# A trunk layer with a chunked recurrence: GpSimd solves 16x16 diagonal blocks on 80 partitions, and TensorE's triangular inverse has two levels in place of three

### What does this kernel compute?

```python
def step(S, xs):
    r_t, w_t, k_t, v_t, a_t, b_t = xs
    sa = jnp.einsum('bhvk,bhk->bhv', S, a_t)
    S = S * w_t[:, :, None, :] + sa[..., None] * b_t[:, :, None, :] + v_t[..., None] * k_t[:, :, None, :]
    return S, jnp.einsum('bhvk,bhk->bhv', S, r_t)
```

### What does the change do?

The diagonal blocks become 16x16. They lie one to a partition, 2 heads x 10 chunks x 4 blocks, on 80 partitions, where each partition held 10 chunks' 8x8 blocks of one place before. The elimination has 14 steps (28 instructions) in place of 6 (12). The joining levels are 3 and 4 (16 to 32, 32 to 64). The DRAM layout of the matrices and of the returned blocks changes with it, the return to `comp` is two transfers in place of one, and `plan` is laid out anew: turn0, turn1 and the last scores stand elsewhere, and the four level-2 jobs are gone. The constants lose the mask of the dropped level.

```diff
@@ -268,23 +268,20 @@
...
-    for i in (3, 4):
-        n = 2 ** i
-        for rows in groups:
-            m = join[rows, i, :].rearrange("p (b n) -> p b n", n=n)
-            ch.link(nc.gpsimd.affine_select(out=m, in_=m, compare_op=ALU.is_ge, fill=0.0, base=0,
-                                            pattern=[[-n, hb // n], [0, n]], channel_multiplier=1))
-            ch.link(nc.gpsimd.affine_select(out=m, in_=m, compare_op=ALU.is_ge, fill=0.0, base=n - 1,
-                                            pattern=[[n, hb // n], [0, n]], channel_multiplier=-1))
-    ch.link(nc.gpsimd.tensor_scalar(kept[:, 0, 0, :], join[:, 3, :], 1.0, None, ALU.mult))
-    for i in (3, 4):
-        ch.link(nc.gpsimd.tensor_tensor(join[:, i, :], join[:, i + 1, :], join[:, i, :], ALU.subtract))
+    n = hb // 2
+    for rows in groups:
+        m = join[rows, 4, :].rearrange("p (b n) -> p b n", n=n)
+        ch.link(nc.gpsimd.affine_select(out=m, in_=m, compare_op=ALU.is_ge, fill=0.0, base=0,
+                                        pattern=[[-n, hb // n], [0, n]], channel_multiplier=1))
+        ch.link(nc.gpsimd.affine_select(out=m, in_=m, compare_op=ALU.is_ge, fill=0.0, base=n - 1,
+                                        pattern=[[n, hb // n], [0, n]], channel_multiplier=-1))
+    ch.link(nc.gpsimd.tensor_scalar(kept[:, 0, 0, :], join[:, 4, :], 1.0, None, ALU.mult))
+    ch.link(nc.gpsimd.tensor_tensor(join[:, 4, :], join[:, 5, :], join[:, 4, :], ALU.subtract))
-    for i in (3, 4):
-        for h in range(2):
-            ch.link(nc.gpsimd.tensor_scalar(kept[:, i, h, :], join[:, i, :], half[:, h:h + 1], None, ALU.mult))
+    for h in range(2):
+        ch.link(nc.gpsimd.tensor_scalar(kept[:, 4, h, :], join[:, 4, :], half[:, h:h + 1], None, ALU.mult))
@@ -1137,11 +1134,12 @@
     NU = 2 * NPAIR
     NS, NQ = 4, 5
     HB, BC = CK // 2, NCK // 2
-    SB = 8
-    FIRST_LV, LAST_LV = 2, 4
+    SB = 16
+    NBK, STRIDE = 2 * NCK * CK // SB, SB * CK + SB
+    FIRST_LV, LAST_LV = 3, 4
     LEVELS = range(FIRST_LV, LAST_LV + 1)
     STEPS = 2 * (SB - 2)
-    MOVED, ZEROS = 5 * 16, NT * 16
+    MOVED, ZEROS = 6 * 16, NT * 16
     HALF = T // 2
     ORDER = [list(range(NCK)), list(range(NCP))[::-1] + list(range(NCP, NCK))[::-1]]
     HEADS = (slice(0, DH), slice(DH, P))
@@ -1158,9 +1156,9 @@
         vt = [("vt", b, u) if now and u % 2 == 0 else None for b in range(2)]
         lv = {(kind, b, n): (kind, b, n, u - 1) if 1 <= u <= NU else None for kind in ("x", "d") for b in range(2) for n in LEVELS}
         turn0, turn1 = ("turn0", "turn1") if 1 <= u <= NU else (None, None)
-        items = [w0, a0, w1, a1, s0, "slot", "scan", sc[0], "slot", sc[1], "slot", sc[2], turn0, "slot", sc[3], turn1, "slot", lv["x", 0, 2], sc[4], "slot", lv["x", 1, 2], "slot", "removal",
-                 lv["d", 0, 2], bk[0], "slot", lv["d", 1, 2], "slot", "exp_in", lv["x", 0, 3], bk[1], "slot", lv["x", 1, 3], "exp_inv", "slot", "pad_b", lv["d", 0, 3], bk[2], "slot", "half0",
-                 lv["d", 1, 3], "exp_ex", "slot", "half1", "pad_k", lv["x", 0, 4], vt[0], "slot", "decay", lv["x", 1, 4], "slot", "far", lv["d", 0, 4], vt[1], "slot", "pad_a", lv["d", 1, 4], "slot", "slot"]
+        items = [w0, a0, w1, a1, s0, "slot", "scan", sc[0], "slot", sc[1], "slot", sc[2], "slot", sc[3], turn0, "slot", sc[4], turn1, "slot", "slot", "removal",
+                 lv["x", 0, 3], bk[0], "slot", lv["x", 1, 3], "slot", "exp_in", "slot", lv["d", 0, 3], bk[1], "slot", "half0", lv["d", 1, 3], "exp_inv", "slot", "half1", "pad_b", bk[2], "slot",
+                 "exp_ex", lv["x", 0, 4], "slot", "pad_k", lv["x", 1, 4], vt[0], "slot", "decay", "slot", "far", lv["d", 0, 4], vt[1], "slot", "pad_a", lv["d", 1, 4], "slot", "slot"]
         return kept_items(u, items)
 
     def kept_items(u, items):
@@ -1228,7 +1226,7 @@
         bktok = sb("bktok", [P, NS, 2 * NCK, DH])
         vtok = sb("vtok", [P, 3, NCK, DH])
         sc = sb("sc", [P, NS, NCK, 2, 2 * CK])
-        blk, prod, comp = sb("blk", [2 * SB, 81 * SB]), sb("prod", [2 * SB, 12 * NCK]), sb("comp", [P, NCK, SB])
+        blk, prod, comp = sb("blk", [NBK, SB * SB + SB]), sb("prod", [NBK, SB * SB // 4]), sb("comp", [P, NCK, SB])
         tt, tm, xm = sb("tt", [P, NCK, HB]), sb("tm", [P, NCK, HB]), sb("xm", [P, NCK, CK])
         near, far = sb("near", [P, NCK, CK]), sb("far", [P, NCK, CK])
         tw = sb("tw", [P, NS, NCK, CK])
@@ -1292,17 +1290,20 @@
                 sp.wait_ge(dve_ev, RANK[G["sc", NCK // 2 - 1, u]])
                 sp.wait_ge(moved, ZEROS + MOVED * u)
                 for h in range(2):
-                    sp.dma_start(lb_d[h, 0:CK * NCK * CK].rearrange("(s c t) -> s c t", s=CK, t=CK), sc[HEADS[h], u % NS, :, 0, 0:CK]).then_inc(moved, 16)
+                    dst = lb_d[h].rearrange("(c y) -> c y", c=NCK)[:, 0:CK * CK].rearrange("c (s t) -> s c t", t=CK)
+                    sp.dma_start(dst, sc[HEADS[h], u % NS, :, 0, 0:CK]).then_inc(moved, 16)
                 sp.wait_ge(moved, ZEROS + MOVED * u + 32)
-                src = lb_d.rearrange("h (b x) -> (h b) x", b=SB)[:, 0:SB * NCK * CK].rearrange("g (n t) -> g n t", t=CK)
-                sp.dma_start(blk[:, 0:SB * NCK * SB].rearrange("g (n k) -> g n k", k=SB), src[:, :, 0:SB]).then_inc(moved, 16)
+                src = lb_d.rearrange("h (b y) -> (h b) y", y=STRIDE)[:, 0:SB * CK].rearrange("n (i t) -> n i t", t=CK)
+                sp.dma_start(blk[:, 0:SB * SB].rearrange("n (i k) -> n i k", k=SB), src[:, :, 0:SB]).then_inc(moved, 16)
 
             def blocks_back(u):
 
                 sp.wait_ge(tinit, MADE + (STEPS + 3) * u + STEPS + 1)
-                sp.dma_start(tb_d, blk[:, 0:SB * NCK * SB]).then_inc(moved, 16)
+                sp.dma_start(tb_d, blk[:, 0:SB * SB]).then_inc(moved, 16)
                 sp.wait_ge(moved, ZEROS + MOVED * u + 64)
-                sp.dma_start(comp[:].rearrange("p c k -> p (c k)"), tb_d.rearrange("g (i x) -> (g i) x", i=SB)).then_inc(moved, 16)
+                for h in range(2):
+                    src = tb_d[h * NBK // 2:(h + 1) * NBK // 2, :].rearrange("(c b) (i k) -> (b i) c k", c=NCK, k=SB)
+                    sp.dma_start(comp[HEADS[h]], src).then_inc(moved, 16)
 
             for rows in HEADS:
                 sp.dma_start(eye[rows, :], ident_d[rows, rows]).then_inc(once_in, 16)
@@ -1378,20 +1379,20 @@
 
             def solve(v):
 
-                t = blk[:, 0:SB * NCK * SB].rearrange("g (i c k) -> g i c k", c=NCK, k=SB)
+                t = blk[:, 0:SB * SB].rearrange("n (i k) -> n i k", k=SB)
                 n = MADE + (STEPS + 3) * v
                 pool.wait_ge(moved, ZEROS + MOVED * v + 48)
                 for s in range(SB - 2):
                     j = s + 1 if v % 2 else SB - 2 - s
                     rows, cols = (slice(j + 1, SB), slice(0, j)) if v % 2 else (slice(0, j), slice(j + 1, SB))
-                    shape = [2 * SB, SB - 1 - j if v % 2 else j, NCK, j if v % 2 else SB - 1 - j]
-                    part = prod[:, 0:shape[1] * NCK * shape[3]].rearrange("g (i c k) -> g i c k", c=NCK, k=shape[3])
+                    shape = [NBK, SB - 1 - j if v % 2 else j, j if v % 2 else SB - 1 - j]
+                    part = prod[:, 0:shape[1] * shape[2]].rearrange("n (i k) -> n i k", k=shape[2])
                     if s:
                         pool.wait_ge(tinit, n + 2 * s)
-                    nc.gpsimd.tensor_tensor(part, t[:, rows, :, j:j + 1].to_broadcast(shape), t[:, j:j + 1, :, cols].to_broadcast(shape), ALU.mult).then_inc(tinit, 1)
+                    nc.gpsimd.tensor_tensor(part, t[:, rows, j:j + 1].to_broadcast(shape), t[:, j:j + 1, cols].to_broadcast(shape), ALU.mult).then_inc(tinit, 1)
                     pool.wait_ge(tinit, n + 2 * s + 1)
-                    nc.gpsimd.tensor_tensor(t[:, rows, :, cols], t[:, rows, :, cols], part, ALU.add).then_inc(tinit, 1)
-                nc.gpsimd.memset(blk[:].rearrange("g (i x) -> g i x", x=NCK * SB + 1)[:, :, 0:NCK * SB:SB], 1.0).then_inc(tinit, 1)
+                    nc.gpsimd.tensor_tensor(t[:, rows, cols], t[:, rows, cols], part, ALU.add).then_inc(tinit, 1)
+                nc.gpsimd.memset(blk[:].rearrange("n (i x) -> n i x", x=SB + 1)[:, :, 0:1], 1.0).then_inc(tinit, 1)
 
             def place(v):
 
@@ -1465,7 +1466,7 @@
                 before = [JOBS[g - R]] if g >= R else []
                 if kind == "x":
                     lv = key[2]
-                    pe.wait_ge(turned, 6 * u + 2 * (lv - FIRST_LV) + b + 1)
+                    pe.wait_ge(turned, 4 * u + 2 * (lv - FIRST_LV) + b + 1)
                 elif kind == "d":
                     before.append(("x", b, key[2], u))
                 emptied(before)
@@ -1497,7 +1498,7 @@
                             mm = heads(bank[:, (2 * i + j) * P:(2 * i + j + 1) * P], bk[:, u % 2, j * NCK + c, :],
                                        aq[:, u % NQ, c].rearrange("p i t -> p (i t)"), True, True)
                 else:
-                    if kind == "x" and key[2] != LAST_LV - 1:
```

(3 more changed lines are left out.)

### What does the profiler show before the change?

How to read it: one execution, slowest core, us unless ns; L and a number is a source line. 1 busy time by engine, 2 the same in 40 slices (tenths; PEclk the granted TensorE clock), 3 DMA queues, 4 the chain that set the end, 5 groups by cost and what they waited for, 6 DMA issues and landing times. The chain is left out here.

```text
span 2943.8 us, 60987 instructions
## 1 busy us (share of the span) xinstructions
PE 2691.4 (91%) x26020; PEld 1538.1 (52%) x26020; DVE 1306.2 (44%) x2324; ACT 558.2 (19%) x1552; POOL 485.5 (16%) x654
## 2 busy tenths in 40 slices
PE   5699989999979599999889999999999999999996
PEld 1367767666657589998744444333333333333332
DVE  1667576676626466665323114422233232222333
ACT  2100011022005355555422111100000000000002
POOL 0104000000015466675131000000000000000000
PEclk8899999999989789999989999999999999999998
DMA  9567555544627312211098878899999999999999
GB/s 408 223 211 212 191 171 196 215 179 179 220 63 154 134 40 48 68 49 45 21 355 339 306 291 341 314 400 403 403 403 404 404 399 394 401 404 405 405 413 353
DMA packets 263749, 777.50 MB, mean 264 GB/s; under 512 B 99986, under 2 KB 161065, under 8 KB 195329
## 3 DMA queue, kind: packets, MB, share of 16 engines
q1 hardware_dynamic: 251216, 712.63, 64.2%
q0 software_dynamic: 11968, 61.92, 7.0%
q10 hardware_dynamic: 368, 0.10, 0.0%
HBM read 707.81 MB, written 66.77 MB: 263 GB/s over the span
## 5 line engine op out<-in xcount | busy, mean ns | idle before, releaser
L2276 PE MATMUL oe_ps<-experts_ring,tail_arena 128*32 128x512 f32 x4096 | 500.2, 603 | 43.2 <-DMA experts_ring<-in_w_up 43.1
L620 DVE SCALAR_TENSOR_TENSOR pj_macc<-pj_mring,head_cond_t,pj_macc 128x1024 f32<-128x1024 f32 x240 | 297.0, 1278 | 186.5 <-DMA pj_mring<-in_w_ada 186.5
L2276 PEld LDWEIGHTS oe_ps<-experts_ring,tail_arena 128*32 128x32 f32 x4096 | 150.7, 111 | 341.2 <-issue 340.1
L732 PE MATMUL pj_ps<-head_hT,head_ring_in 128*128 128x320 f32 x1104 | 312.1, 436 | 6.6 <-DVE head_hT L593 4.2
L2309 PE MATMUL oe_ps<-experts_ring,oe_hidt 128*32 128x512 f32 x2880 | 312.0, 592 | 0.0
L2284 PE MATMUL oe_ps<-experts_ring,tail_arena 128*32 128x512 f32 x2048 | 272.2, 598 | 0.0
L732 PEld LDWEIGHTS pj_ps<-head_hT,head_ring_in 128*128 128x128 f32 x1104 | 210.8, 191 | 96.0 <-DVE head_hT L593 6.6
L2648 DVE SCALAR_TENSOR_TENSOR oe_hid_s<-oe_hid_s,oe_gcol_s,oe_ps 128x512 f32<-128x512 f32 x16 | 12.0, 747 | 534.6 <-ACT oe_hid_s L2490 534.6
L2381 PE MATMUL oe_ps<-experts_ring,tail_arena 128*128 128x512 f32 x480 | 220.8, 609 | 17.4 <-DMA experts_ring<-in_w_out 12.9
L732 PE MATMUL pj_ps<-pj_t,pj_s 128*128 128x320 f32 x736 | 210.3, 439 | 7.0 <-DVE pj_t L599 7.0
L2309 PEld LDWEIGHTS oe_ps<-experts_ring,oe_hidt 128*32 128x32 f32 x2880 | 108.0, 110 | 201.0 <-issue 201.0
(11 more groups left out here) (414 smaller groups left out, 3952.7 us busy)
## 6 DMA issues: line engine op xcount, KB each, us to landing
experts_ring<-in_w_gate SPq DMA_DIRECT2D x128, 1024.0 KB, 23.9
experts_ring<-in_w_up SPq DMA_DIRECT2D x128, 1024.0 KB, 26.2
experts_ring<-in_w_down SPq DMA_DIRECT2D x128, 1024.0 KB, 22.6
experts_ring<-in_w_out SPq DMA_DIRECT2D x68, 1024.0 KB, 7.3
pj_mring<-in_w_ada SPq DMA_DIRECT2D x64, 1024.0 KB, 9.7
head_ring_in<-in_w_in SPq DMA_DIRECT2D x23, 2048.0 KB, 8.5
ada_ring<-in_w_ada SPq DMA_DIRECT2D x16, 2048.0 KB, 19.5
scratch_z<-pj_stage POOLq DMA_DIRECT2D x19, 640.0 KB, 8.0
```

Source lines behind the costliest of these rows:

```text
L620: a = nc.vector.scalar_tensor_tensor(acc, w, scalar, acc, ALU.mult, ALU.add)
L732: mm = pe.matmul(bank(name, b)[:, 0:TH], a[:, k, :], h[:, k, :], start=(k == 0), stop=(k == KH - 1))
L2276: pe.matmul(ps[32 * i:32 * i + 32, bank, :], xe[:, k, GROUPS[i % 2]], w[:, kk * DE + 512 * (i // 2):kk * DE + 512 * (i // 2) + 512], start ...
```

### How long did it take before?

| what | value |
|---|---|
| median of 3 runs | 2950.79 us (2949.8 to 2956.48) |
| profiled execution | 2945.5 us, span 2943.8 us |
| mean granted TensorE clock | 0.958 |
| busy in the span | PE 2691.4 us (91%), DVE 1306.2 (44%), ACT 558.2 (19%), POOL 485.5 (16%) |
| busy in 1200 to 1250 us | PE 48.06, DVE 29.93, ACT 27.53, POOL 31.96 of 50, granted clock 1.00 |
| busy in 1450 to 1500 us | PE 27.75, DVE 6.71, ACT 11.83, POOL 10.50 of 50, granted clock 0.66 |
| POOL waits for DMA rw_blk<-scratch_lb, 1100 to 1400 us | 18.3 us, 11 times |
| POOL rw_tt<-rw_comp (`place`), 1100 to 1400 us | 23 instructions, mean 1096 ns |

### What did the forecast say?

TensorE, 95% busy, was taken to bound the steady stretch by a thin margin over latency loops; with the loops then at about 26 us, a unit takes 26.3 us, 1 us less over some 14 units: 2937 us, between 2912 and 2963.

### Did it help?

Run time went up by 0.79%.

The changed kernel takes 2973.39 us (median of 4 runs, 2967.17 to 2982.15) beside 2950.3 us (2945.63 to 2956.48) for the kernel before: ratio 1.0079, 95% interval 1.0046 to 1.0112. It is slower by about 23 us. The profiled execution has a span of 2980.4 us, 36.6 us above that of before.

A forecast was written before the change was run, and what follows sets the result against it.

The forecast's parts named there:

- The size of the solve: GpSimd's elimination: dependent instructions rise from 12 to 28, adding 4 to 5 us, so about 7 us becomes 11 to 12.
- TensorE's saving: Four TensorE jobs per unit go; a level is worth about 3.1 us a unit, TensorE alone allowing about 24.4 us.
- the 5.4 us a unit that GpSimd waited for the exponential: GpSimd's wait, 59.4 us in 11 units, taken as the slack that pays for the longer solve.
- GpSimd's loop: Solve, blocks back through DRAM, place, front, scaled_r, next solve on GpSimd: claimed to close at 25 to 26.4 us.
- the front: GpSimd's five instructions between place and scaled_r in its loop, put at 5.6 us.
- the blocks' return: Solved blocks back through DRAM: about 3.4 us before, put at some 4.2 us with short pieces.
- The way named for the slower side: Short solve instructions cost 0.45 us beside VectorE: solve 14 us, loop 29 us, kernel 2972 us; slower had chance 0.25.

### Why was the prediction wrong?

The forecast was 2937 us with 0.60 for faster; measured were 2973 us, slower by 0.8%.

- **The main cause: GpSimd's solve became 4.2 us longer a unit (6.8 to 11.0 us), and most of such a lengthening goes into the time of every unit.** With 12 of the 28 elimination instructions, the other steps left out of the computation and everything else as changed, the solve took 4.6 us, the unit 25.1 us and the kernel 2931.6 us, 42 us less. Lengthened alone, the kernel before is slow: 16 more instructions made its solve 5.1 us longer, its unit 3.9 us longer (30.5 for 26.6), and it took 3013.4 us. At that rate (3.9 / 5.1 = 0.76) the 4.2 us are worth about 3.2 us a unit; the measured growth is 1.6 us, so the dropped level and the rest of the change gave back about 1.6 us. That split is an estimate across two kernels.

- **The size of the solve was right.** The forecast was 11 to 12 us, from a fixed part per instruction and an unchanged sum of elements. The short instructions have a median of 0.26 to 0.27 us, against 0.43 us before for the products.

- **TensorE's saving was right in its work and wrong in its worth.** A level was counted as 3.1 us a unit, which would let TensorE alone make a unit in 24.4 us. The matmuls of that level did go, 80 of 240 a unit, but TensorE's busy time fell only from 26.0 to 25.1 us a unit, part of it at the lower clock, while the unit grew from 27.4 to 29.1 us (ten middle units of each trace). It waits for others, and what it no longer does is mostly idle time. Even with the short solve it was busy for 23.9 us of a unit of 26.0 us.

- **The step that failed: the 5.4 us a unit that GpSimd waited for the exponential were taken as slack that would pay for a longer solve.** They paid for a part only. The exponential stands in ScalarE's static order, between steps that hang on TensorE and VectorE, and these hang on the end of the solve. With the longer solve in the kernel before, GpSimd still waited 4.6 us a unit for the exponential while the unit grew by 3.9 us. In the changed kernel the wait fell to 2.2 us a unit, so 3.2 us were taken up, and the unit grew all the same. With 2.4 us of GpSimd's work a unit moved to VectorE there, the total wait in 300 us rose from 19.3 to 48.6 us and the kernel took 2977.7 us: the time freed turned into waiting. No run gave the exponential another place in ScalarE's order, so that this order is the link is read from the list and the traces.

- **GpSimd's loop was summed along its own work, with no wait in it, at 25 to 26.4 us, and the unit was put at 26.3.** The terms as given add up to 24.5 to 25.5 us only. On the measure that the forecast used, memsets between 1100 and 1400 us, the unit is 29.0 us. The loop, as means over the units of that stretch (us, from the timeline; the front's 6.5 us hold 0.6 us of waiting for loads):

| GpSimd's loop | forecast | before | changed |
|---|---|---|---|
| end of solve to `place` | 4.2 | 4.0 | 5.5 |
| `place` | 2.2 | 2.2 | 1.0 |
| front | 5.6 | 5.7 | 6.5 |
| wait for the exponential | none | 5.4 | 2.2 |
| scaled_r | 1.5 | 1.5 | 1.5 |
| up to the solve, mostly waiting for the blocks | none | 1.7 | 1.3 |
| solve | 11 to 12 | 6.9 | 11.0 |
| unit | 26.3 | 27.4 | 29.0 |

So the two waits that were put at nothing are some 3.4 us, the blocks' return was 1.3 us longer than its term, and the front 0.9 us. In the first unit the return needed 4.7 us from the end of the solve to `place`, where the kernel before needed 3.4, and later units 4.9 to 6.6. This longer return belongs to the new layout, and no run took it away by itself.

- **Left out too were the edges by which the end of the solve holds the other engines at the head of a line.** VectorE's line starts with the scan, which waits for a shift that GpSimd does behind the solve (53.6 us of waiting in 300, for 24.3 before, up to 8.7 us at a time), and TensorE waited up to 3.4 us for the own half, also behind it.

- **No single edge was found that carries the loss.** With the shift moved to VectorE the median stayed at 2973.4 us (unit 27.6 in the trace). With the own half ahead of the solve it rose to 2984.2. With the two instructions that make kd and the shift both moved it was 2966.6 (unit 27.3), still above before. How the 1.6 us divide among these edges, the longer return and the lower clock was not settled.

- **The way named for the slower side gave the right time (2972 us) by luck.** It supposed 0.45 us for each short instruction, a solve of 14 us and a loop of 29 us. The instructions cost what the forecast itself had supposed, and with a solve of 14 us the other terms make 27.5 us, not 29. The unit of 29.0 us came from the waits, with a solve of 11.0 us.

### What carries over to other kernels?

In a software pipeline with a static order on every engine, an idle wait is slack only if what it waits for does not itself move with the work to be lengthened; follow the releaser back until the chain either ends in the bounding engine or returns to the start. A dependent chain on a slow engine costs by its instruction count: 28 instructions on the same 560 elements per operation took 11.0 us where 12 took 6.8. Lengthening the suspect in the old kernel by dummy instructions, before the change is built, would have shown the price: 0.76 us of time a unit for each us of solve.

### What was not expected of the hardware?

- **GpSimd slows beside some of VectorE's work.** In the kernel before, the two halves of `place` took 2.19 us while the scan ran on VectorE and 1.00 us in the first unit, where the scan had ended; one short product in the changed kernel's solve took 0.92 us beside a two-input VectorE instruction, its neighbour of the same form 0.29. Timeline of the kernel before, around 1234 us, and of the changed kernel, around 1214 us:

```profile
1234.15 2.19 POOL L1404 TENSOR_TENSOR rw_tt<-rw_comp,mixers_kept 128x160 f32<-128x160 f32 x2
1234.22 1.80 DVE L1701 TENSOR_TENSOR_SCAN rw_cs<-mixers_reset,rw_sg 128x640 f32<-128x640 f32 x1 [2.33 <-POOL rw_sg L1346]
```

```profile
1213.75 0.29 POOL L1394 TENSOR_TENSOR rw_blk<-rw_blk,rw_prod 80x56 f32<-80x56 f32 x1
1214.08 0.82 DVE L1719 SCALAR_TENSOR_TENSOR rw_aq<-rw_kk,rw_e_ex 128x640 f32<-128x640 f32 x1
1214.12 0.92 POOL L1392 TENSOR_TENSOR rw_prod<-rw_blk 80x56 f32<-80x56 f32 x1
```

  The Trainium skill, "GPSIMD Engine Reference", section "Key points", says that GpSimd shares its SBUF interfaces with VectorE and contends with VectorE instructions that have two SBUF inputs; by that rule, these rows agree, as the VectorE instruction at 1214.08 reads rw_kk and rw_e_ex, both in SBUF, and the scan at 1234.22 mixers_reset and rw_sg.

- **The number of partitions did not matter to GpSimd, the count of instructions did.** A product of 14 elements took 0.21 us and one of 56 elements 0.29 us on 80 partitions; before, the shortest one, 60 elements on 16 partitions, took 0.29 us.

- **The clock fell with the starving.** The changed kernel's granted clock in 1100 to 1400 us is 0.97, where the kernel before and the one with the short solve have 1.00. Busy time and clock of a stretch where it drops and its neighbours (changed kernel, columns as above), then a part of that stretch in finer steps, and the matmul that ended TensorE's idle time in it:

```profile
1270.00:1280.00 10.00, 9.10 (x229) 8.08 (x225) 3.30 (x8) 6.18 (x25) 8.51 (x25) 1.00 0.04 11
1280.00:1290.00 10.00, 7.15 (x110) 7.04 (x108) 4.54 (x8) 1.34 (x6) 7.31 (x9) 0.67 0.20 49
1290.00:1300.00 10.00, 9.63 (x310) 9.25 (x306) 5.74 (x14) 6.24 (x23) 2.01 (x2) 0.99 0.26 44
```

```profile
1280.00:1282.00 2.00, 1.40 (x34) 1.26 (x30) 1.02 (x1) 0.00 (x0) 0.95 (x2) 1.00 0.24 23
1282.00:1284.00 2.00, 0.00 (x0) 0.00 (x0) 2.00 (x5) 0.07 (x1) 1.11 (x3) 0.84 0.71 202
1284.00:1286.00 2.00, 1.75 (x27) 1.78 (x29) 0.57 (x2) 1.06 (x5) 1.84 (x3) 0.50 0.07 21
```

```profile
1284.25 0.48 PE L1459 MATMUL rw_zo<-rw_vtok,rw_bktok 64*64 64x64 f32 x4 [2.85 <-DVE rw_st L1745]
```

  The clock falls while TensorE stands idle for 2.85 us, in a line's first part, and the work behind that runs at 0.50. A mean of 0.67 is a mixture of the two levels, 2.4 and 1.2 GHz. It follows from the waits and adds to them: a shortfall of 0.03 over 300 us is some 9 us of full clock, under 1 us a unit, part of it while TensorE stood anyway. That is an estimate; what of the lost time the clock accounts for was not tried by itself. The Trainium skill, "TensorE: Matmul & The Clock Gate", section "What's actually happening", says that the clock is gated by how busy the engine has lately been; with that rule the rows agree.
